# Four tiles in the last group of down operands, the last stage's first rows and half slabs split under the last visits, and three of six output sums on GpSimd

## The edit

1. `GROUPS` is (4, 4, 4, 3, 3, 4): the blocks work on 4, 8, 8, 7, 6, 7 and 4 tiles. The sum is 44 as before.
2. For the visits from `SHARED` = 23 on, VectorE does steps 1, 3 and 6 only (`add_shared`), and GpSimd steps 2, 4 and 5 (`share`), between its sums of squares.
3. In visits 24 to 27 one row each of the last stage's activations is made (`x_high`, `ple_row`), and in visits 25 and 26 half of each of the first two slabs is split (`first_weights`, `first_low`), in the places that visits four tiles deep leave free; SP loads these halves early (`load_ple`). The other halves are split in quarters behind the last visit. The rows are taken in the order `X_ORDER`.
4. `first_two` starts with the four rows that are there, runs the two slabs side by side, and does `turn_p` before row 12 of 16 instead of ahead of all. On VectorE the inverse root and all that belongs to `p` stand behind the last row.

```diff
-GROUPS = (4, 4, 4, 4, 3, 3)
-FIRST = (0, 4, 8, 12, 16, 19)
+GROUPS = (4, 4, 4, 3, 3, 4)
+FIRST = (0, 4, 8, 12, 15, 18)
...
+SHARED = ND - 5
+X_ORDER = (8, 9, 10, 11, 0, 1, 2, 3, 12, 13, 14, 15, 4, 5, 6, 7)
...
+def added_by(v):
+    return 6 * v if v <= SHARED else 6 * SHARED + 3 * (v - SHARED)
...
@@ SP
                 load_down(n)
+                if n == ALL - 4:
+                    load_ple(True)
...
             sp.wait_ge(S["part_low"], 7 * (ALL - 1))
-            for s in (0, 1):
-                load(Slab(PLE_N + s), w_pg_v[:, :, s * P:(s + 1) * P])
+            load_ple(False)
...
@@ PE
+            def first_two():
+                def tile(s, n):
+                    k = X_ORDER[n]
+                    if s == 0:
+                        pe.wait_ge(S["x_low"], 2 * KD + n + 1)
...
+                pe.wait_ge(S["added"], added_by(ND - 1))
+                pe.wait_ge(S["first_low"], 2)
+                for n in range(4):
+                    tile(0, n)
+                pe.wait_ge(S["added"], added_by(ND))
+                for n in range(4):
+                    tile(1, n)
+                for n in range(4, HK):
+                    tile(0, n)
+                    tile(1, n)
+                stats(2)
...
+                for n in range(HK + 1, KD):
+                    if n == HK + 4:
+                        pe.wait_ge(S["root_ready"], 2)
+                        turn_p()
+                    tile(0, n)
+                    tile(1, n)
...
-            pe.wait_ge(S["added"], 6 * ND)
-            turn_p()
...
@@ ScalarE
             def squares_of(v):
-                act.wait_ge(S["added"], 6 * (v + 1))
+                act.wait_ge(S["added"], added_by(v + 1))
+                if v >= SHARED:
+                    act.wait_ge(S["shared"], 3 * (v - SHARED + 1))
...
                 elif v > ND - 8:
-                    extra = lambda: squares_of(v - 1)
+                    def extra():
+                        squares_of(v - 1)
+                        if v > ND - 5:
+                            x_high(X_ORDER[v - ND + 4], V_PLE)
+                        if v in (ND - 3, ND - 2):
+                            first_weights(v - ND + 3)
...
@@ VectorE
+            def add_shared(i, step, m, par):
...
+                if step in (1, 3, 6):
+                    dve.wait_ge(S["prod_done"], 7 * s + {1: 4, 3: 6, 6: 7}[step])
+                    a, t, block = {1: (0, 0, y), 3: (0, HT, z), 6: (1, 0, x)}[step]
+                    tile = h_all[:, m + a, t:t + HT]
+                    tt(tile, tile, block, ALU.add).then_inc(S["added"], 1)
...
                     window(n, n % 2, landings_of(n, n % 2), q, "down", 2 * ((v - 1) % 8))
+                if v > ND - 5:
+                    ple_row(v - ND + 4)
+                if v in (ND - 3, ND - 2):
+                    first_low(v - ND + 3)
...
@@ GpSimd
+            def share(v):
+                m, par, s, done = 2 * (v % 8), 1 - v % 2, NS + v, 3 * (v - SHARED)
+                g, u = g_row[par], u_row_f[par]
+                one, two = h_all[:, m, :], h_all[:, m + 1, HT:T]
+                pool.wait_ge(S["copied"], 4 * s + 2)
+                pool.tensor_tensor(two, two, u[:, HT:T], ALU.add).then_inc(S["shared"], 1)
+                pool.wait_ge(S["copied"], 4 * s + 4)
+                pool.wait_ge(S["shared"], done + 1)
+                pool.tensor_tensor(two, two, u[:, 0:HT], ALU.add).then_inc(S["shared"], 1)
+                pool.wait_ge(S["added"], added_by(v) + 2)
+                pool.tensor_tensor(one, one, g, ALU.add).then_inc(S["shared"], 1)
```

More of the change, by code:

```diff
@@ L397, in cells, with quarters_of @@
             return x[:, a * HT:b * HT]
+        def quarters_of(x, early):
+            at = HK // 2 * P if early else 0
+            return halves(x[:, :])[:, :, at:at + HK // 2 * P]
         views = [(xh[:, 0:HK, 0:HT], xl[:, 0:HK, 0:HT]), (xt_h[:, 1], xt_l[:, 1]), (xt_h[:, 2], xt_l[:, 2]),
@@ L447, in layer @@
         act_stored = sem("act_stored")
+        ple_landed = [sem(f"ple_slab_landed{i}") for i in range(2)]
         h_back = sem("h_back")
@@ L1230, in _ @@
                 visit(0, v % 2, NS + v)
-            for b in range(1, BLOCKS):
+            for b in range(1, BLOCKS - 1):
                 with pe.Fori(0, 2) as j:
@@ L1234, in _ @@
                         visit(b, i, 2 * j + (NS + 4 * b + i))
-            pe.wait_ge(S["added"], 6 * ND)
-            turn_p()
+            for v in range(ND - 4, ND):
+                visit(BLOCKS - 1, v % 2, NS + v)
             def project(j, s):
@@ L1562, in _ @@
             act.wait_ge(S["v_stored"], 16 * NH)
[L1564 to L1571, removed]
             def t_scale(k, *which):
@@ L1752, in _ @@
                 visit(v)
+            for n in (4, 5):
+                x_high(X_ORDER[n], V_PLE)
+            act.wait_ge(S["prod_done"], 7 * ALL - 2)
+            rest_weights(0, 0, "rest_high")
             act.wait_ge(S["prod_done"], 7 * ALL - 1)
-            high(Slab(PLE_N))
+            rest_weights(0, 1, "w_high_done")
+            x_high(X_ORDER[6], V_PLE)
+            x_high(X_ORDER[7], V_PLE)
+            rest_weights(1, 1, "rest_high")
+            act.wait_ge(S["prod_done"], 7 * ALL)
+            rest_weights(1, 0, "w_high_done")
             squares_of(ND - 1)
@@ L1762, in wp @@
                 act.activation(act_h[:, 2, 0:512], wp_raw, ACT.Copy).then_inc(S["wp_high"], 1)
-            norm_high(2, V_PLE, Slab(PLE_N + 1))
+            for k in X_ORDER[HK:HK + 4]:
+                x_high(k, V_PLE)
+            root(2)
+            for k in X_ORDER[HK + 4:]:
+                x_high(k, V_PLE)
             act.wait_ge(S["p_copied"], 3)
@@ L2187, in out_step @@
                     low(Slab(OUT_N + c + 2))
-            def norm_low(phase, gain, slab):
-                for k in range(KD):
-                    if k == LEAD:
-                        low(slab)
-                    if k == LEAD + 3:
-                        invert_root(phase)
-                    norm_split(phase, gain, KD * phase, k)
-                V.wait()
             def t_sums(k):
@@ L2508, in add_squares @@
                 add(1, 1)
-                with pool.Fori(1, KD // 2) as j:
-                    add(2 * j, 0)
-                    add(2 * j + 1, 1)
+                if phase == 2:
+                    for v in range(ND - 7, ND):
+                        if v >= SHARED:
+                            share(v)
+                        add(2 * (v - ND + 8), 0)
+                        add(2 * (v - ND + 8) + 1, 1)
+                else:
+                    with pool.Fori(1, KD // 2) as j:
+                        add(2 * j, 0)
+                        add(2 * j + 1, 1)
+            def share(v):
[9 more added lines that the diff above has]
+                pool.tensor_tensor(one, one, g, ALU.add).then_inc(S["shared"], 1)
             def multiply(g):
```

98 lines of the change are left out of this document (71 added, 27 removed).

## The program it belongs to

```
gate, up = split(rmsnorm(h, g_ffn) @ w_gate_up, 2)          # width 5632 = 44 tiles
h = h + (silu(gate) * up) @ w_down                          # "down"
h = h + sigmoid(rmsnorm(h, g_ple) @ w_ple_gate) * (p_i @ w_ple_proj)   # the last stage, "ple"
y = rmsnorm(h, g_final)
```

## Baseline

| | |
|---|---|
| time, median of 3 runs | 2353.88 us (2353.14 to 2356.29) |
| the profiled execution's own time | 2355.11 us |
| its span | 2353.3 us |
| PE busy | 2271.7 us, 97% |
| VectorE busy | 1637.1 us, 70% |
| ScalarE busy | 1075.0 us, 46% |
| GpSimd busy | 189.8 us, 8% |
| share of the chain that ended last | PE 90%, DVE 4%, DMA 2%, ACT 1% |

### Its profile

One profiled execution on the slowest core, in us unless ns is written; L12 is line 12 of the kernel. 1 busy time (PEld: TensorE's weight loads), 2 busy tenths in 40 slices (PEclk: granted clock), 3 DMA queues, 4 the chain that ended last, 5 costly groups with the idle time before them and its releaser, 6 DMA issues.

```text
span 2353.3 us, 45755 instructions
## 1 busy us (share of the span) xinstructions
PE 2271.7 (97%) x18543; PEld 2221.0 (94%) x18543; DVE 1637.1 (70%) x2116; ACT 1075.0 (46%) x1621; POOL 189.8 (8%) x87
## 2 busy tenths in 40 slices
PE   7999999999999999999999999999899999989995
PEld 6988898888999999999999999999899999979995
DVE  5355655564257888888888888888677777884332
ACT  5334454443245554544445454544444444564432
POOL 0031112201221000000000000000000000121110
PEclk9999999999999999999999999999999999999998
DMA  7455565543335445454545455457956775423322
GB/s 253 139 159 160 164 199 180 166 122 127 93 89 158 128 135 162 130 167 139 170 139 170 139 157 152 135 162 248 296 155 169 230 193 159 134 77 97 104 81 73
DMA packets 487664, 359.41 MB, mean 153 GB/s; under 512 B 8321, under 2 KB 469202, under 8 KB 486649
## 3 DMA queue, kind: packets, MB, share of 16 engines
q1 hardware_dynamic: 470457, 345.15, 49.5%
q10 hardware_dynamic: 17112, 12.95, 1.7%
HBM read 301.23 MB, written 57.29 MB: 152 GB/s over the span
## 4 chain that ended last, share of the span: by engine, by line
PE 90%; DVE 4%; DMA 2%; ACT 1%; issue 1%; SPq 1%; POOL 0%; ACTq 0%; DVEq 0%; POOLq 0%
PE acc L1130 39%; PE acc L687 30%; PE scores L1130 15%; PE scores L687 2%; PE mail_bank L687 1%; PE o_bank L687 1%; DVE w_low L2269 1%; DVE w_low L1823 1%; DMA region<-in_x_prompt 1%; DVE x_low L1831 1%; DMA x_low<-act_low_rows 0%; DMA key_pages<-in_w_down 0%; PE mail_bank L851 0%; SPq L621 0%; ACT w_high L1293 0%
## 5 line engine op out<-in xcount | busy, mean ns | idle before, releaser
L1130 PE MATMUL acc<-x_high,w_high 128*128 128x260 f32 x1584 | 449.5, 284 | 12.8 <-DVE w_low L2269 10.3
L1130 PE MATMUL acc<-x_low,w_high 128*128 128x260 f32 x1584 | 448.2, 283 | 0.0
L1130 PE MATMUL acc<-x_high,w_low 128*128 128x260 f32 x1584 | 448.0, 283 | 0.0
L687 PE MATMUL acc<-x_high,w_high 128*128 128x260 f32 x2048 | 432.5, 291 | 10.8 <-DVE w_low L1823 6.1
L687 PE MATMUL acc<-x_high,w_low 128*128 128x260 f32 x2048 | 416.8, 284 | 0.0
L687 PE MATMUL acc<-x_low,w_high 128*128 128x260 f32 x2048 | 416.8, 284 | 0.0
L2269 DVE TENSOR_TENSOR w_low<-raw,w_high 128x1024 fp32r<-128x1024 f32 (+4 forms) x252 | 285.7, 1134 | 121.5 <-ACT w_high L1619 120.5
L687 PEld LDWEIGHTS acc<-x_high,w_high 128*128 128x128 f32 x2048 | 319.0, 191 | 33.5 <-issue 24.2
L2269 DVE TENSOR_TENSOR w_low<-key_pages,w_high 128x1024 fp32r<-128x1024 f32 (+4 forms) x252 | 283.5, 1132 | 88.5 <-ACT w_high L1619 87.7
L687 PEld LDWEIGHTS acc<-x_low,w_high 128*128 128x128 f32 x2048 | 319.3, 190 | 0.1
L687 PEld LDWEIGHTS acc<-x_high,w_low 128*128 128x128 f32 x2048 | 319.2, 190 | 0.0
(11 more groups left out here) (293 smaller groups left out, 4000.8 us busy)
## 6 DMA issues: line engine op xcount, KB each, us to landing
raw<-in_w_gate_up SPq DMA_DIRECT2D x44, 1024.0 KB, 6.3
key_pages<-in_w_gate_up SPq DMA_DIRECT2D x44, 1024.0 KB, 7.4
raw<-in_w_in SPq DMA_DIRECT2D x32, 1024.0 KB, 7.3
act_high_rows<-late_rounded SPq DMA_DIRECT2D x22, 910.0 KB, 5.3
act_low_rows<-late_rounded SPq DMA_DIRECT2D x22, 910.0 KB, 6.9
key_pages<-in_cache_k SPq DMA_DIRECT2D x32, 512.0 KB, 5.9
late<-in_cache_v SPq DMA_DIRECT2D x32, 512.0 KB, 6.0
raw<-in_w_out SPq DMA_DIRECT2D x16, 1024.0 KB, 6.0
```

The lines of the kernel that those rows point to most:

```text
L687: return pe.matmul(o, l, r, start=start, stop=stop)
L1130: return pe.matmul(bank, w, x, start=start and first, stop=last, skip_group_check=True)
```

## Timing with the edit

Change in run time: +0.29%.

The changed kernel takes **2361.67 us** (median of 7 runs, 2359.4 to 2364.44), the kernel before beside it 2355.05: ratio 1.0029, 95% interval 1.0018 to 1.004, that is +6.8 us, between +4.2 and +9.4. The forecast was slower, 2360.5 us, a difference of +6.6.

The account below looks back on a forecast made before the run. PE sets the pace in longer visits; VectorE and GpSimd, one after the other, bound the last block. -10.1 + 14.9 + 3.1 - 1.3 = +6.6 us on the profiled 2355.1 gives 2361.7, median 2360.5 us; range 2350 to 2367.

Parts of the forecast that it names:

- Groups: Blocks 1 to 5: one tile less in each of four visits, at PE's pace of 2.52 us a tile: -10.1 us.
- Operands of the last group: Visit 20: loads of 9072 KB need 31.2 us, with 28.1 from first issue to use: +3.1 us.
- Last block: Visits 24 to 27: VectorE and GpSimd, one after the other, take 52.2 us against 37.3: +14.9 us.
- one after the other: Last block: VectorE's and GpSimd's times add up, 13.1 us a visit, 14.2 in visits 25 and 26.
- The check on the kernel before: Its last block's visits: VectorE's 7.45 us plus 2.4 for two GpSimd sums make 9.85, against 9.90 measured.
- Half the price for 260 columns: Last block: a GpSimd sum of 260 columns taken at half of the 1.2 us, giving GpSimd 4.8 us a visit.
- Behind the last visit: From visit 27 to the last stage's loop: 39.4 us with hand-overs, against 40.7: -1.3 us.
- The clock: Rival: PE's waits in the last block and ahead of the loop lower the granted clock twice, +5: 2365.5 us; 15%.
- GpSimd's sums do not hide: Denies the rival that GpSimd's sums hide in the last block, visits at PE's pace: block +4.2, 2346.7 us; 15%.
- Half of it: Rival: PSUM sums run beside GpSimd, no wait for ScalarE, operands in time: block +10.9, 2353.4 us; 18%.

Follow-up runs that it names:

- groups alone: Kernel before with only the change's group table and its places for the squares and their sum: 2352.92 us, -0.7 us against the kernel before.
- GpSimd all but out: Changed kernel, GpSimd's three output sums of visits 23 to 27 and second norm's sums of squares cut to 4 columns: -2.1 us against the kernel before.
- slabs first: Changed kernel with the last stage's third and fourth slab loads issued ahead of the wait for `wp_low`: +0.9 us against the kernel before.
- six sums on VectorE: Changed kernel with all six output sums of every visit on VectorE: +7.3 us against the kernel before, ratio 1.0031.

## Afterwards

### Why the prediction was right

- **Groups, -10.1:** as counted, 17.6 and 15.05 us a visit; the run with the groups alone confirms the balance, -0.7 us where 0.8 was expected.
- **Operands of the last group, +3.1:** measured 3.5 in the trace (3.3 to 4.2 in the nine runs with these loads), and 2.6 of the time when a quarter of the bytes is left out. The time from issue to landing, 31.2 us by the rate of group 3, was 31.0, that is 300 GB/s. The Trainium skill's 358 GB/s ("SBUF — State Buffer", section "A bandwidth-pool intuition that's wrong"), by which, as an estimate, nothing would have been late, is met here in stretches only: the trace has 353 GB/s from 1974 to 1978 and 290 from 1982 to 1986.
- **Last block, +14.9:** measured +14.1, and the visits 10.9, 14.5, 14.2, 11.8 for 11.3, 14.8, 14.8, 11.3. The size is right by two errors that cancel. VectorE by itself, with its wait for ScalarE, was put at 8.3 + 1.1 + 0.6 = 10.0 us a full visit; with GpSimd all but out the two full visits take 11.0 and 11.5. Its rows were priced well (in the second of them 11 weight rows, three sums, the `x_low` row and the half slab make 9.5), its waits were not: 2.0 us, of which 0.98 is for `x_high`. GpSimd was put at 4.8 us; it costs 14.5 - 11.0 = 3.5 and 14.2 - 11.5 = 2.7, of which the three sums are 2.2 and 1.8 (2.4 in the sum) and the squares 1.3 and 0.9 (2.4 in the sum, since part of them falls into VectorE's wait). So "one after the other" holds for a VectorE row with both inputs in SBUF, but not for the whole time of a visit.
- **The check on the kernel before, 9.85 for 9.90,** on which "one after the other" was founded, held by the same luck. Of GpSimd's two sums in that visit the first (2075.76 to 2077.30) ran beside a row that reads PSUM and beside a wait of VectorE, and drew out only the row behind that wait, by 0.16 us:

```profile
2077.01 0.71 DVE L2269 TENSOR_TENSOR w_low<-raw,w_high 128x384 fp32r<-128x384 f32 x1 [0.54 <-ACT w_high L1619]
```

The second drew out the sum at 2077.64 by 1.12. GpSimd cost 1.3 us of that visit and not 2.4; the other 1.1 went with VectorE's waits, this one of 0.54 and three shorter ones, which the sum of 7.45 leaves out.
- **Half the price for 260 columns** was close: with no row of VectorE beside it GpSimd's sum of 260 lasts 0.74 us (below) where one of 520 lasts 1.29. One length could not show that the fixed part is small.

```profile
2048.96 0.74 POOL L2638 TENSOR_TENSOR late<-late,sums 128x260 f32<-128x260 f32 x1
```

- The cost of GpSimd is nearer to the Trainium skill's rule ("SBUF — State Buffer", section "Who interferes with whom") than to my sum: the row that reads PSUM kept its 0.41 us beside GpSimd, as the rule says, where the forecast let nothing of it pass. With the three PSUM rows free, GpSimd would have cost 4.8 - 1.0 = 3.8 us a visit.
- **Behind the last visit, -1.3:** measured -1.9, step by step: 19.5 us to the first copy (19.3), 7.2 to the end of `wp_low` (7.3), 12.0 to the loop (12.4). The gate that was named, the third slab behind `wp_low`, is shown by the run that moves it. Of the 8.4 us in which PE is said to stand still, 2.4 are the transposes; and 19.3, 3.4, 3.9 and 12.4 add up to 39.0, not 39.1.
- **The clock, 0 in the sum:** the step that was left out. The wait ahead of the loop brought the granted clock down to 0.50 and cost 2.0 us; without that wait (slabs first) it stayed at 1.00. It was a rival with 15%, priced at 5 us for two falls.
- **The total, +6.6 for +6.8,** is luck in part: the clock's 2.0 us and 0.4 of the operands were missing, and 0.8 too much for the last block, 0.6 too much for the tail and 0.8 between the two traces ahead of all that was changed made up for them.
- **Rivals:** GpSimd's sums do not hide (six sums on VectorE: block 2.4 us shorter, not longer). *Half of it* was right as to the PSUM rows, and wrong as to the operands and the wait for ScalarE.

### What to carry to other kernels

Work that goes from VectorE to GpSimd is no relief while both read SBUF: here three sums moved so added 1.1 and 0.8 us to the full visits (14.5 and 14.2 against 13.4), and GpSimd alone needs 0.74 us for what VectorE does in 0.41. When time in front is filled, look at once for the next wait on the way to the end: 8.4 us were filled here, and all but 2 came back, as a load that had been hidden behind them. A wait of the engine that sets the pace may be what another engine works in, so taking it away can give nothing; and a sum of busy times that meets the measured time is no proof while the waits are not in it.

### What was not expected of the hardware

The exclusion of VectorE and GpSimd shows from GpSimd's side too. With sums of 4 columns, GpSimd's timeline has

```profile
2079.60 0.20 POOL L2641 TENSOR_TENSOR late<-late,sums 128x4 f32<-128x4 f32 x1
2081.28 0.97 POOL L2644 TENSOR_TENSOR late<-late,sums 128x4 f32<-128x4 f32 x1 [1.48 <-ACT sums L1665]
```

The second began 0.31 us behind VectorE's half slab of 1.23 us (2080.97, above) and ended at 2082.25, just behind it at 2082.20: four columns took as long as the VectorE row had left.

The granted clock did not follow the wait alone. Visit 26 began behind 2.5 us of idle time in the change and in the run with the slabs first, and the 3 us after that had a granted clock of 0.66 in the one and 1.00 in the other:

```profile
2079.00:2082.00 3.00, 2.98 (x17) 3.00 (x18) 3.00 (x5) 1.93 (x4) 1.31 (x1) 0.66 0.01 3
```

```profile
2076.80:2079.80 3.00, 2.91 (x24) 2.94 (x24) 2.96 (x5) 2.06 (x4) 1.25 (x1) 1.00 0.00 0
```

The visit took 14.2 us in both, since VectorE set its length. Why the clock fell in one of them stays open.
